# Late modulation halves and chunks of x laid out contiguously in HBM, in a decoder layer on eight cores

**Profile.** One profiled execution on the slowest core, in us unless ns is written; L12 is line 12 of the kernel. 1 busy time (PEld: TensorE's weight loads), 2 busy tenths in 40 slices (PEclk: granted clock), 3 DMA queues, 4 the chain that ended last, 5 costly groups with the idle time before them and its releaser, 6 DMA issues.

```text
span 290.1 us, 3135 instructions; the slowest of 8 cores (283.3 to 290.1 us)
## 1 busy us (share of the span) xinstructions
PE 237.9 (82%) x1192; PEld 131.7 (45%) x1192; DVE 125.5 (43%) x228; ACT 79.5 (27%) x156; POOL 15.0 (5%) x22
## 2 busy tenths in 40 slices
PE   0278999999897499779999996994999999776572
PEld 0056676678454258556687652442233333211110
DVE  0534576866344826666474879804420000010002
ACT  2823222333531024323426645441200000000000
POOL 4000000000527000000000000000000000000000
PEclk9999999999889979979999999998798898899999
DMA  6999999999999999997799759999999999999971
GB/s 156 311 342 333 265 312 292 304 328 264 334 264 305 267 306 325 275 317 246 240 299 331 303 136 341 315 350 337 311 346 349 338 346 341 349 328 348 342 264 38
DMA packets 18799, 86.27 MB, mean 297 GB/s; under 512 B 2347, under 2 KB 2987, under 8 KB 12896
## 3 DMA queue, kind: packets, MB, share of 16 engines
q1 hardware_dynamic: 17320, 82.59, 88.2%
q0 software_dynamic: 768, 2.62, 3.6%
q10 hardware_dynamic: 696, 0.87, 1.1%
HBM read 85.25 MB, written 0.30 MB: 295 GB/s over the span
## 4 chain that ended last, share of the span: by engine, by line
DMA 49%; PE 33%; DVE 10%; issue 3%; ACT 3%; SPq 1%; DVEq 0%
DMA main<-dn_dram 11%; DMA wraw<-wkv_dram 11%; DMA ringc<-gu_dram 10%; PE ps L983 9%; DMA VA<-ada_l_dram 7%; DMA KTb<-wkv_dram 7%; PE ps L1249 5%; DMA xs<-xT_dram 4%; PE ps L1126 3%; PE ps L1179 3%; DVE acc_l L697 2%; PE ps L1004 2%; PE ps L943 1%; PE ps L1055 1%; PE ps L1082 1%
## 5 line engine op out<-in xcount | busy, mean ns | idle before, releaser
L983 PE MATMUL ps<-whi,hhi 128*128 128x512 f32 x96 | 40.9, 426 | 1.0 <-ACT VB L549 1.0
L983 PE MATMUL ps<-whi,hlo 128*128 128x512 f32 x96 | 38.5, 402 | 0.0
L983 PE MATMUL ps<-wlo,hhi 128*128 128x512 f32 x96 | 38.4, 400 | 0.0
L697 DVE SCALAR_TENSOR_TENSOR acc_l<-ring_a,silc,acc_l 128x1024 f32<-128x1024 f32 x24 | 30.8, 1281 | 11.2 <-DMA ring_a<-ada_l_dram 10.7
L679 DVE TENSOR_TENSOR wlo<-wraw,whi 128x512 fp32r<-128x512 f32 (+1 forms) x20 | 16.7, 835 | 25.1 <-ACT whi L464 25.1
L983 PEld LDWEIGHTS ps<-whi,hhi 128*128 128x128 f32 x96 | 18.6, 194 | 12.5 <-issue 5.9
L464 ACT ACTIVATE whi<-wraw 128x512 fp32r<-128x512 f32 (+1 forms) x20 | 14.3, 716 | 35.1 <-PE ps L983 19.6
L983 PEld LDWEIGHTS ps<-whi,hlo 128*128 128x128 f32 x96 | 18.5, 193 | 4.2
L983 PEld LDWEIGHTS ps<-wlo,hhi 128*128 128x128 f32 x96 | 18.8, 195 | 3.3
L921 DVE TENSOR_TENSOR actn<-ps,sil 128x512 f32<-128x512 f32 (+1 forms) x3 | 1.9, 647 | 39.5 <-ACT sil L626 39.5
L1249 PE MATMUL ps<-ringz,xof 128*64 128x512 f32 (+1 forms) x64 | 15.7, 642 | 0.8 <-ACT xof L619 0.7
(11 more groups left out here) (184 smaller groups left out, 350.5 us busy)
## 6 DMA issues: line engine op xcount, KB each, us to landing
ring_a<-ada_l_dram SPq DMA_DIRECT2D x28, 512.0 KB, 19.3
main<-ada_e_dram SPq DMA_DIRECT2D x8, 1024.0 KB, 18.0
main<-wq_dram SPq DMA_DIRECT2D x4, 1024.0 KB, 27.5
main<-w_dram SPq DMA_DIRECT2D x4, 1024.0 KB, 23.7
main<-wo_dram SPq DMA_DIRECT2D x4, 1024.0 KB, 10.6
ringz<-gu_dram SPq DMA_DIRECT2D x4, 1024.0 KB, 13.8
main<-gu_dram SPq DMA_DIRECT2D x4, 1024.0 KB, 29.0
main<-dn_dram SPq DMA_DIRECT2D x4, 1024.0 KB, 32.2
```

The source lines that it names most:

```text
L697: ins = STT(acc_l[:, :], w_, s_, acc_l[:, :], ALU.mult, ALU.add)
L983: mm = MM(bank[:, :], H[h][:, kk, P * t:P * t + P], split(p, w)[:, c0:c0 + 512], start=(kk == 0 and i == 0), stop=(kk == KD - 1 and i == 2))
```

**Starting point.**

| | us |
|---|---|
| median of 3 runs | 292.97 |
| lowest, highest | 291.75, 299.78 |
| the profiled execution | 291.93 |
| its span (slowest core, 5) | 290.1 |
| spans of the 8 cores | 283.3 to 290.1 |

**Task.**

```python
mod = jax.nn.silu(c) @ w_ada[l] + b_ada[l]              # 1024 x 6144 weights
sh_m, sc_m, gt_m, sh_f, sc_f, gt_f = jnp.split(mod, ADA_CHUNKS, axis=-1)
h = rmsnorm(x, g_mix[l]) * (1.0 + sc_m[:, None]) + sh_m[:, None]
proj = h @ w_in[l]
# ... MoBA heads and NSA heads on proj give o_a and o_b
mix = jnp.concatenate([o_a, o_b], axis=-1)[:, :S]
x = x + gt_m[:, None] * (mix @ w_out[l])
h = rmsnorm(x, g_ffn[l]) * (1.0 + sc_f[:, None]) + sh_f[:, None]
gate, up = jnp.split(h @ w_gu[l], 2, axis=-1)
x = x + gt_f[:, None] * ((jax.nn.silu(gate) * up) @ w_down[l])
```

**Patch.** The host stores the late halves as `(32, 128, 1024)`, each one contiguous, and x as 4 contiguous chunks `(4, 128, 2, 576)`. The two loads name the new places; the source rows keep their lengths (4096 B and 4608 B) and SBUF's side is the same. On every engine the order and the waits of the instructions are the same.

```diff
             for i in range(4):
-                sp.dma_start(xs[:, 2 * i:2 * i + 2, :], xT[:, 2 * i:2 * i + 2, :]).then_inc(s_x[i], 16)
+                sp.dma_start(xs[:, 2 * i:2 * i + 2, :], xT[i]).then_inc(s_x[i], 16)
@@
                     sp.wait_ge(s_lc, h - 7 if h < 12 else h - 3)
-                sp.dma_start(late_slot(h), ada_l[h // 2, :, D * (h % 2):D * (h % 2) + D]).then_inc(late_sem(h)[0], 16)
+                sp.dma_start(late_slot(h), ada_l[h]).then_inc(late_sem(h)[0], 16)
@@
     later = (2, 4, 3, 5)
-    ada_l = np.stack([ada[:, :, g] for g in later], 0).reshape(4, P, 4, SLOT_W).transpose(0, 2, 1, 3)
-    ada_l = ada_l.reshape(16, P, SLOT_W)
+    ada_l = np.stack([ada[:, :, g] for g in later], 0).transpose(0, 2, 1, 3).reshape(4 * KD, P, D)
@@
-            xT=np.ascontiguousarray(np.concatenate([xrows, xrows[:, :, own]], 2)),
+            xT=np.ascontiguousarray(np.concatenate([xrows, xrows[:, :, own]], 2).reshape(P, 4, 2, XW).transpose(1, 0, 2, 3)),
```

**Forecast.** DMA was taken to bound 20 to 119 us and 168 to 281 us, PE the stretch between; -4.7 us in the first and -1.1 us in the last sum to -5.8, from 292.4 to 286.6 us, range 281.9 to 293.5.

**Outcome.**

| | before | changed |
|---|---|---|
| median us | 292.7 (4 runs) | 284.65 (4 runs) |
| the profiled execution, its span | 291.93, 290.1 | 284.49, 282.7 |
| spans of the 8 cores | 283.3 to 290.1 | 276.2 to 282.7 |

The account below looks back on a forecast made before the run.

Parts of the forecast that it names:

- Same packets, another price: All loads: packet count stays 18799; a late 4 KB row falls from 0.228 to 0.194 us, 0.034 less.
- The sum over the second part (4.7 us): From 20 to 119 us: cheaper late halves and x bring data earlier and PE's path follows, -4.7 us.
- x, 0.9 us: Start, 2 to 10 us: contiguous x saves at most 1.8 us; half of it, 0.9 us, was taken.
- 14 halves at 0.034 us: Late halves issued up to 100.4 us, before the `KTb` load: 128 rows each, 0.034 us saved a row, 3.8 us.
- the lead of PE at 75.88: After the wait at 63.33 goes and 0.5 us is saved at the start, PE is 1.6 us early.
- PE's clock at 0: Matmuls after the wait at 93.73: shorter waits may spare some of 1.04 us, but the next data wait swallows it, 0.
- The middle's halves at 0: From 119 to 168 us: late halves 14 to 27 save nothing, hidden by PE, busy 45.9 of 49 us.
- The last part (-1.1 us): FFN stage, from 168 us: the last 4 late halves pass through full engines at 0.034 us less a row, -1.1 us.
- Nothing changes: Rival, all late loads: 4 KB rows are dear for shortness or other cores' reads, not stride; 292.4 us, chance 0.27.
- Slower: Rival, 20 to 119 us: rows 4 KB apart make engines meet in the same HBM part; 299.7 us, chance 0.09.
- It gains more: Rival, 20 to 119 us: strided halves also slow what passes beside them, near 338 GB/s after; 282 us, chance 0.12.
- the prediction's signs of being wrong: Row price falls but FFN still starts at 168 us; price stays; or 8 KB rows beside the halves change theirs too.

Follow-up runs that it names:

- its repetition: The changed kernel measured again as it is, beside the one with dn's last load as two contiguous halves; ratio 0.9744 to the kernel before.
- x_only: Kernel before with only x laid out contiguously, late halves still strided; ratio 0.9999 to the kernel before.
- mid14: Kernel before with x and late halves 14 to 27 contiguous, 0 to 13 and 28 to 31 strided; ratio 0.9995 to the kernel before.
- step8k_own: Changed kernel with each late half in its own place, rows 8 KB apart, the 4 KB between unused; ratio 1.0038 to the kernel before.
- first14: Kernel before with x and late halves 0 to 13 contiguous, 14 to 31 strided; ratio 0.9714 to the kernel before.
- step12k: Changed kernel with each late half in its own place, its 4 KB rows 12 KB apart; ratio 0.9700 to the kernel before.
- step5k: Changed kernel with each late half in its own place, its 4 KB rows 5 KB apart; ratio 0.9775 to the kernel before.
- step9k: Changed kernel with each late half in its own place, its 4 KB rows 9 KB apart; ratio 0.9798 to the kernel before.
- dn_halves: Changed kernel with dn's last load, split into strided halves, laid out as two contiguous halves; ratio 0.9722 to the kernel before.

**Why the prediction was right, and where a term was off.**

**Same packets, another price: right.** The page has 18799 packets and 12896 under 8 KB in both. Late rows at the end went from 0.228 us (core 5) to 0.188 (core 7), where near 0.194 was forecast; over eight cores the step is smaller, 0.213 to 0.194.

**The sum over the second part (4.7 us): the mechanism right, the size too small.** This is the term that was off: 6.8 us from slowest to slowest core, 6.5 in the mean of the cores, 5.2 on core 5 alone. The path does follow the data: `KTb` and the compressed branch are early by the same 6.8 us, and the eight cores at full engines move 321 GB/s instead of 306. Inside the term:
- *x, 0.9 us: too much.* x alone gives 0.9999. From 2 to 10 us the queue of the changed kernel moves 1.92 MB at a share of 86.8%, 0.237 us per 4 KB against the 0.243 of the earlier trace rows. So nearly all of the high price there remains without x's step of 18 KB.
- *14 halves at 0.034 us: too little.* I took the price of halves 28 to 31 for all. The early ones were dearer. These are the DMA packets of core 5 from 33 to 60 us, before:

```profile
DMA packets 1850, 8.28 MB, mean 307 GB/s; under 512 B 212, under 2 KB 223, under 8 KB 1343
...
q1 hardware_dynamic: 1828, 8.23, 98.9%
```

and after:

```profile
DMA packets 2032, 8.89 MB, mean 329 GB/s; under 512 B 226, under 2 KB 228, under 8 KB 1542
...
q1 hardware_dynamic: 2024, 8.85, 98.7%
```

Before, 507 rows of 8 KB take 197 of the queue's 427 us, and 1120 rows of 4 and 3 KB (4.08 MB: about 624 and 496) the other 230. With the 3 KB rows at the contiguous price per byte, 72 us, a late row cost (230 - 72) / 624 = 0.254 us. After: 490 rows of 8 KB take 193 of 426 us, about 784 late rows and 530 of 3 KB (4.84 MB) take 234, and a late row costs (234 - 77) / 784 = 0.200. This is an estimate, since some rows there are of 2 KB. The difference is 0.054 us on this core, and 14 x 128 x 0.054 / 16 = 6.0 us, where `KTb` was 5.1 us early. The same working on all eight cores gives 0.240 us before (0.21 to 0.26) and 0.199 after: a difference of 0.041, or 4.6 us for the 14 halves, of the 6.5 by which the cores' mean is early. The other 2 us have no price here. Part of them comes earlier: from 29 to 32 us the cores' mean went from 244 to 319 GB/s, which is 3 x 16 x (1 - 244/319) = 11 us of the engines' time over some 146 rows of 3 and 4 KB, or 0.08 us each. Whether the halves also slowed the rows beside them can't be told from these sums. The price of a row is not one number: it depends on what passes at the time.

On core 5 the lead of PE at 75.88 was 2.9 us, where 1.6 was forecast: the wait at 63.33 and the 0.80 us before the query projection at 78.81 both went. So 2.17 us of wait stayed at 89.57, where 0.95 was forecast, although the data came 4.2 us early instead of 3.6.

**PE's clock at 0: right up to the last wait for data, and left out behind it.** I wrote that the next wait for data swallows what a better clock gives. Behind the compressed branch there is no such wait, and PE sets the pace (45.9 of 49 us busy). There the clock has a price that all cores show, in the kernel before, the changed one and its repetition: from the first matmul of the compressed branch to the FFN's first load they take 41.6 us with the granted clock at 1.00 (the full 2.4 GHz), 42.1 at 0.98 and 43.2 to 44.6 at 0.92 to 0.96. Core 5 went from 43.7 to 41.6 us, which is why its lead grew from 5.2 to 7.3 us; the 1.01 us of the row at 119.27 is one part of it. Core 5's sums for 119 to 161 us, before and after:

```profile
119.00:161.00 42.00, 38.95 (x197) 26.45 (x195) 26.38 (x49) 18.21 (x36) 0.00 (x0) 0.94 0.90 286
```

```profile
119.00:161.00 42.00, 40.78 (x228) 28.62 (x228) 28.17 (x57) 20.24 (x39) 0.00 (x0) 1.00 0.85 284
```

But the slowest core after is core 7, with the clock down as it was on core 5 before (0.96 and 0.94; 3.68 us for the same row): 43.3 us against 43.7, a gain of 0.4 us. Three of eight cores had the full clock there before, five in the changed kernel, six in its repetition; the mean stretch went from 42.8 to 42.2 us. Whether shorter waits bring the full clock more often is suggested by these counts (3, 3 and 4 of 8 in x_only, mid14 and step8k_own; 7 in first14 and step12k; but 5 and 4 in step5k and step9k), not shown.

**The middle's halves at 0: right**, by `mid14`.

**The last part (-1.1 us): not seen, and not excluded.** From the FFN's first load to the end of the span the eight cores take 120.5 us in the mean before, 120.6 in the changed kernel and 119.9 in its repetition. Core 5 takes 115.9 us to the end of `dn`'s last matmul (160.8 to 276.7), against 116.7 before (168.15 to 284.84), with a granted clock of 0.85 against 0.93. `first14`, whose last four halves are strided, has the same ratio as the changed kernel, but takes 121.4 us in that mean. At the 0.02 us a row measured there, the four halves would be worth 4 x 128 x 0.02 / 16 = 0.6 us. Differences of that size don't stand out from the runs.

**The rivals.** "Nothing changes" rested on `dn`'s halves, at 0.179 us a row with an 8 KB step. That figure can't carry it. By the same working on all eight cores, in the 7 us that end 7.1 us before the end of each span, such rows cost 0.182 us before and 0.188 in the changed kernel (0.12 to 0.24 by core), and the contiguous ones of `dn_halves` 0.157 (0.11 to 0.20). The spread hides a difference of 0.03, and that the penalty needs full engines is not shown. "Slower", because rows come nearer, is refuted by the step of 5 KB and by the change itself. "It gains more" (over 8 us) was nearly reached, and its mechanism, that halves slow what passes beside them, is neither shown nor excluded: the second part went to 320 GB/s, not to 338. Nor can the sums tell whether the 8 KB rows beside the halves changed their price, one of the prediction's signs of being wrong.

Of the two rules of the Trainium skill, "DMA: Bandwidth & Descriptors", the 512 B for line rate ("Specifications") would have given 0. The trace disagrees: rows of 4 KB move at 308 GB/s or at 330 with the engines full, by their step. The row on power-of-two pitches ("Latency and other measured facts") has slower copies from pitches of 512 KiB on. I read it as saying that nothing happens below: here the effect is there at 8 KB, and padding each row by 1 KB cures it, as padding by 4 KiB does in that row.

**What to carry to other kernels.**

When loads set the pace, compare the bytes that pass at a full DMA share between stretches: 303 against 338 GB/s was the sign. About half of that gap (320 after) was due to where the rows of one kind of load lay. Keep the rows of a load off a step of 8 KB when they are shorter than the step, and be wary of 16 and 32 KB; joining the rows up does it, and so does padding each to 5 or 12 KB. Price a row in the stretch whose time you want to save, and on more than one core: core 5 gave 0.054 us, all eight 0.041. Compare slowest core with slowest core before you name a cause: core 5 gained 2 us by its clock, the time of the kernel 0.4. Where a stretch behind the loads hangs on PE, keep a term for the clock.

**What the runs showed that was not expected.**

- With the engines full, 4 KB rows with a step of 8 KB lower what the eight cores move in the mean from 330 GB/s to 308 or 313 (33 to 60 us), and it is the step, not the joining: 12 KB is as good as 4 KB (ratios 0.9700 and 0.9732), 8 KB in places of their own (1.0038) as bad as before.
- The kernel is slow at 32 KB too (1.0056) and half slow at 16 KB (0.9871), but from 33 to 60 us and at the last halves rows at these steps cost nearly what contiguous ones do (0.19 to 0.20 us). Their loss comes at other times and, at 32 KB, mostly on two cores.
- Padding that is never read costs nothing that can be measured: at 12 KB the late weights take three times the room.
- The same 8 KB step cost about 0.04 us a row from 33 to 60 us and about 0.02 at the last halves, in the mean of the cores.
